# Two networks on one core: blocks joined, convolution products moved, and the last mixer's values made beside its scores

**Profile.** The page is one execution under the profiler, slowest core; times in us unless marked ns, Lnnn a source line. Parts: engine busy times, 40 slices in busy tenths (PEclk is TensorE's granted clock), DMA queues, the critical chain, the costliest instruction groups (busy, mean ns, idle before and its releaser), DMA issues. The chain is left out here.

```text
span 2700.0 us, 46670 instructions
## 1 busy us (share of the span) xinstructions
PE 2462.3 (91%) x18974; PEld 2333.8 (86%) x18974; DVE 1951.2 (72%) x3277; ACT 1449.4 (54%) x2632; POOL 12.8 (0%) x20
## 2 busy tenths in 40 slices
PE   7898999988989999799998979999988999977998
PEld 6688999977889999789998879997788999855997
DVE  5476788754867886668887768886459888757885
ACT  6444555355445553656744556746464674524663
POOL 0000000000000000000000000000000000000000
PEclk8799999988999999899999989999989999988999
DMA  5122668731135577214565624573334457611452
GB/s 212 47 94 104 225 222 303 302 110 60 66 142 216 210 307 297 96 46 141 195 258 219 233 84 155 199 297 108 141 111 172 149 195 296 264 63 63 173 199 82
DMA packets 63654, 462.91 MB, mean 171 GB/s; under 512 B 7184, under 2 KB 7376, under 8 KB 7504
## 3 DMA queue, kind: packets, MB, share of 16 engines
q1 hardware_dynamic: 63440, 459.92, 45.8%
HBM read 458.85 MB, written 1.05 MB: 170 GB/s over the span
## 5 line engine op out<-in xcount | busy, mean ns | idle before, releaser
L751 PE MATMUL psum<-arena_rounded,upper_rounded 128*128 128x256 f32 (+2 forms) x5112 | 1454.4, 285 | 123.4 <-PEq L652 40.4
L752 PE MATMUL psum<-arena_rounded,upper_rounded 128*128 128x256 f32 (+2 forms) x5112 | 1441.5, 282 | 0.0
L753 PE MATMUL psum<-arena_rounded,ring_rounded 128*128 128x256 f32 (+2 forms) x5112 | 1440.5, 282 | 0.0
L751 PEld LDWEIGHTS psum<-arena_rounded,upper_rounded 128*128 128x128 f32 (+2 forms) x5112 | 978.2, 191 | 143.0 <-issue 81.6
L567 DVE TENSOR_TENSOR ring_rounded<-ring,upper_rounded 128x1024 fp32r<-128x1024 f32 (+4 forms) x958 | 840.8, 899 | 356.8 <-ACT upper_rounded L558 352.3
L558 ACT ACTIVATE upper_rounded<-ring 128x1024 fp32r<-128x1024 f32 (+4 forms) x958 | 750.8, 795 | 587.1 <-PE psum L753 485.9
L752 PEld LDWEIGHTS psum<-arena_rounded,upper_rounded 128*128 128x128 f32 (+2 forms) x5112 | 981.9, 192 | 0.7 <-issue 0.5
L753 PEld LDWEIGHTS psum<-arena_rounded,ring_rounded 128*128 128x128 f32 (+2 forms) x5112 | 979.2, 192 | 0.0
L589 DVE SCALAR_TENSOR_TENSOR ada_sum<-ring,small,ada_sum 128x1024 f32<-128x1024 f32 x168 | 215.1, 1281 | 2.4 <-DMA ring<-stream_dram 1.1
L2482 DVE SCALAR_TENSOR_TENSOR arena<-psum,cols,arena 128x255 f32<-128x255 f32 (+1 forms) x352 | 153.3, 478 | 57.3 <-ACT arena L2449 54.2
L2449 ACT ACTIVATE arena<-psum,cols 128x256 f32<-128x256 f32 x176 | 89.4, 560 | 73.0 <-PE psum L753 73.0
(11 more groups left out here) (521 smaller groups left out, 2538.8 us busy)
## 6 DMA issues: line engine op xcount, KB each, us to landing
ring<-stream_dram SPq DMA_DIRECT2D x434, 1024.0 KB, 4.8
const<-const_dram SPq DMA_DIRECT2D x1, 1540.0 KB, 14.9
x<-x_dram SPq DMA_DIRECT2D x1, 1024.0 KB, 4.8
out_dram<-x SPq DMA_DIRECT2D x1, 1024.0 KB, 3.9
cols<-cols_dram SPq DMA_DIRECT2D x1, 978.0 KB, 11.7
const<-const_dram SPq DMA_DIRECT2D x1, 67.0 KB, 4.5
pos<-positions_dram SPq DMA_DIRECT2D x1, 64.0 KB, 6.0
cols<-cols_dram SPq DMA_DIRECT2D x1, 4.0 KB, 4.3
```

The costliest lines, as they stand in the source:

```text
L751: pe.matmul(out, upper, x[0][:, b.k, :], start=(b.k == 0), stop=False)
L752: pe.matmul(out, upper, x[1][:, b.k, :], start=False, stop=False)
L753: ins = pe.matmul(out, lower, x[0][:, b.k, :], start=False, stop=(b.k == nk - 1))
```

**Old kernel.**

- median of 3 runs: 2697.58 us (2695.21 to 2702.38)
- the profiled execution: 2701.74 us, span 2700.0 us
- TensorE matmul, busy: 2462.3 us (91%), 18974 instructions
- VectorE, busy: 1951.2 us (72%), 3277
- ScalarE, busy: 1449.4 us (54%), 2632
- mean granted TensorE clock: 0.952
- HBM read: 458.85 MB, 170 GB/s over the span

**Reference program.**

```python
def first_block(x, ...):
    for l in range(2):
        h = rms_norm(x, attn_norm[l])
        gate_cols, mla_cols, rwkv_cols, conv_cols = split(h @ w_in[l])
        o_a = mla_branch(mla_cols, ...) @ mla_w_o[l]
        o_b = rwkv7_branch(rwkv_cols, h, ...) @ rwkv_w_o[l]
        o_c = short_conv_branch(conv_cols, conv_w[l]) @ conv_w_o[l]
        g = sigmoid(gate_cols).reshape(1, 256, 3, 1024)
        x = x + (g[:, :, 0] * o_a + g[:, :, 1] * o_b + g[:, :, 2] * o_c) @ w_out[l]
        x = x + square(relu(rms_norm(x, mlp_norm[l]) @ w_up[l])) @ w_down[l]
    return x

def conformer_conv_module(h, ...):                 # mixer 0 of the second network
    u = glu(h @ w_pw1 + b_pw1)
    u = causal_dwconv(u, dw_w, dw_b)               # 31 taps, 1024 channels
    return silu(layer_norm(u, ln_g, ln_b)) @ w_pw2 + b_pw2

def stick_breaking_layer(h, w_qkv, w_out):         # mixer 3, 16 heads of 64
    q, k, v = heads(h @ w_qkv); q = q * 64 ** -0.5
    for t0 in (0, 128):
        t1 = t0 + 128
        z = einsum('bthd,bshd->bhts', q[:, t0:t1], k[:, :t1])
        valid = arange(t1)[None, :] < arange(t0, t1)[:, None]
        s = where(valid, softplus(z), 0.0)
        later = cumsum(s, axis=3, reverse=True) - s
        a = where(valid, exp(log_sigmoid(z) - later), 0.0)
        blocks.append(einsum('bhts,bshd->bthd', a, v[:, :t1]))
    return concatenate(blocks, axis=1) @ w_out

# every layer of the second network
    x = layer_norm(ALPHA * x + (1 + gate1) * mixer(x * (1 + scale1) + shift1))
    x = layer_norm(ALPHA * x + (1 + gate2) * conv_ffn(x * (1 + scale2) + shift2))
```

**Patch.**

- The recurrent block and the block of gates and feed-forward network become one block; from the second step on the gates wait until the branch's last projection is stored.
- Instead of two sets, one list of 140 semaphores is used from its two ends in turn; a block clears those that the one before it took.
- In the matrix inversion of the recurrent branch, transposes and the convolution's pieces stand between the two half products of a level instead of behind both.
- In the convolution module TensorE filters three tiles and VectorE five.
- The stick-breaking mixer's values, scores, weights, output split and output projection are one block; the value products stand among those of the groups, and the mask is an added constant ahead of softplus instead of multiplications behind softplus and behind the exponential.
- In the last normalization ScalarE applies gain and shift, and the result is written in four pieces within the same block.

The diff, changes of indentation alone left out, cut:

```diff
-            g["sb_out", i] = by_rounds(matrix("sb_w_out_2", (0,), D, tiles(0, KD)))
+            g["sb_out", i] = by_rounds(matrix("sb_w_out_2", (0,), D, tiles(0, KD)), TOGETHER)
...
-        "strict": np.concatenate([p < f, np.ones((P, P)), p < f], 1),
+        "strict": p < f,
+        "strict_add": np.concatenate([np.where(p < f, 0.0, NEG), np.zeros((P, P))], 1),
...
 def fused(chip):
-    used, other = chip.semaphores.sets[chip.semaphores.turn], chip.semaphores.sets[1 - chip.semaphores.turn]
-    chip.semaphores.turn = 1 - chip.semaphores.turn
-    with chip.nc.Block(no_gpsimd_drain=True) as block:
-        @block.gpsimd
-        def _(pool):
-            pool.sem_clear(range(other[0].num, other[-1].num + 1))
-        yield Stage(block, used)
+    sems = chip.semaphores
+    other = sems.last
+    st = Stage(None, sems.all if sems.turn == 0 else sems.all[::-1], other)
+    sems.turn = 1 - sems.turn
+    with chip.nc.Block(no_gpsimd_drain=True) as st.block:
+        if other:
+            @st.block.gpsimd
+            def _(pool):
+                pool.sem_clear(range(min(s.num for s in other), max(s.num for s in other) + 1))
+        yield st
+    sems.last = st.taken
...
-                if n == 1:
+                if b == 0 and n == 1:
...
-                if n >= 3:
+                if b == 0 and n >= 3:
                     pe.wait_ge(turned_copied, 2)
                     conv(pe, 2)
...
+    def banks_empty(pe, step):
+        if step:
+            pe.wait_ge(branches_stored, KD)
-        gated = project(chip, st, ("gates", l), KD, gates, per=3, x=h)
+    gated = project(chip, st, ("gates", l), KD, gates, per=3, x=h, entry=banks_empty)
...
 def first_layer(chip, l):
     mla_branch(chip, l)
-    rwkv_and_conv(chip, l)
-    merge_branches(chip, l)
+    with fused(chip) as st:
+        merge_branches(chip, st, l, rwkv_and_conv(chip, st, l))
...
-            for k in range(KD if not last else 0):
+            for k in range(KD):
                 act.wait_ge(normed, k + 1)
+                if last:
+                    act.activation(xs[:, k, :], xs[:, k, :], ACT.Identity, scale=gain[:, k:k + 1],
+                                   bias=shift[:, k:k + 1]).then_inc(lower_ready, 1)
+                    continue
...
+    if last:
+        @st.block.sync
+        def _(sp):
+            for n in range(KD // 2):
+                part = slice(2 * n * T, 2 * (n + 1) * T)
+                sp.wait_ge(lower_ready, 2 * (n + 1))
+                sp.dma_start(chip.out[:, part], chip.x[:, part]).then_inc(chip.out_written, 16)
+            sp.wait_ge(chip.out_written, 16 * (KD // 2))
...
-    on_pe, on_dve = (2, 3, 4, 7), ((0, 1), (5, 6))
+    on_pe, on_dve = (3, 5, 7), ((0, 1), (2, 4), (6,))
+    diagonals_by = (4, 8, 14, 20, 38, 56, 75, len(pe_taps))
...
-            taps(pe, 2 * TAPS_CC, 2 * TAPS_CC)
+            taps(pe, TAPS_CC + half, 2 * TAPS_CC - half)
...
-                inserts={8: lambda pe: taps(pe, 0, half), 10: lambda pe: taps(pe, half, TAPS_CC - half),
-                         12: lambda pe: taps(pe, TAPS_CC, half),
-                         14: lambda pe: taps(pe, TAPS_CC + half, TAPS_CC - half)})
+                inserts={10: lambda pe: taps(pe, 0, half), 12: lambda pe: taps(pe, half, TAPS_CC - half),
+                         14: lambda pe: taps(pe, TAPS_CC, half)})
...
 def stick_breaking(chip, i):
...
-    project_tokens(chip, ("sb_v", i), None, KD, lambda tt, n: v[:, tt, n * BANK:(n + 1) * BANK], x=h)
...
+            scores(0)
+            scores(1)
+            values(0, range(KD))
+            sums(0)
+            sums(1)
+            values(1, range(KD // 2))
+            pe.wait_ge(v_taken, NT)
+            weighted(0)
+            scores(2)
+            weighted(1)
+            scores(3)
+            values(1, range(KD // 2, KD))
+            sums(2)
+            sums(3)
+            pe.wait_ge(v_taken, 2 * NT)
+            weighted(2)
+            weighted(3)
...
+            def mask(g):
+                (z, _, t), ps = buffers[g % 2], scores_of(g)
+                dve.wait_ge(scores_ready, g + 1)
+                for part, add in masks:
+                    dve.scalar_tensor_tensor(part(z), part(ps), scale, add, ALU.mult, ALU.add).then_inc(masked, 1)
+                dve.wait_ge(masked, 2 * g + 2)
+                dve.scalar_tensor_tensor(t, z, -1.0, z, ALU.mult, ALU.max).then_inc(size_ready, 1)
...
+            mask(0)
+            mask(1)
+            softplus(0)
+            softplus(1)
+            w.dve(dve, begins + 1)
+            take_values(0)
+            exponents(0)
+            exponents(1)
+            w.dve(dve, last_of(0))
+            take(0)
+            mask(2)
+            take(1)
+            mask(3)
+            lower_of(0)
+            lower_of(1)
+            softplus(2)
+            softplus(3)
+            take_values(1)
+            exponents(2)
+            exponents(3)
+            w.dve(dve, last_of(1))
+            take(2)
+            take(3)
+            lower_of(2)
+            lower_of(3)
+        def entry(pe, step):
+            pe.wait_ge(out_taken, len(groups))
+        return ("sb_out", i), KD, chip.split(o_upper, o), lower_ready, entry
...
-        with stage(chip) as (block,):
-            @block.sync
-            def _(sp):
-                sp.dma_start(out, chip.x[:, :]).then_inc(chip.out_written, 16)
-                sp.wait_ge(chip.out_written, 16)
```

More of the change, by code:

```diff
@@ L875, in norm @@
[L875 to L928, removed]
-                                         ALU.mult, ALU.add).then_inc(centred, 1)
-            if center:
-                dve.wait_ge(centred, count)
-            def finish(j):
-                dve.wait_ge(scaled, j + 1)
-                after(chain, j)
-            for j in range(count):
-                dve.wait_ge(root_ready, j // n // 4 + 1)
-                source = dst if center else src
-                if bias:
-                    ins = dve.tensor_tensor(plain[:, j, :], source[:, j, :], rstd_of(j), ALU.mult)
-                else:
-                    ins = dve.scalar_tensor_tensor(dst[:, j, :], source[:, j, :], gain(j), rstd_of(j),
-                                                   ALU.mult, ALU.mult)
-                ins.then_inc(scaled, 1)
-                if j and after:
-                    finish(j - 1)
-            if after:
-                finish(count - 1)
@@ new lines, in _, with mix, epilogue @@
+    @st.block.vector
+    def _(dve):
+        if l:
+            dve.tensor_scalar(rest_v, chip.col(("v_mu", l), rows=R_MV), -1.0, 1.0, ALU.mult, ALU.add)
+        dve.tensor_scalar(rest, chip.col(("mu", l), 0, 8), -1.0, 1.0, ALU.mult, ALU.add).then_inc(rest_ready, 1)
+    def mix(names, act_more, dve_more):
+        def epilogue(block, s, banks, steps):
+            @block.scalar
+            def _(act):
+                for i, n in enumerate(names):
+                    s["act_step"](act, i)
+                    if n == "xwa":
+                        act.wait_ge(rest_ready, 1)
+                    act.wait_ge(s["ready"], s["through"](i))
+                    rows = mixed[n].shape[0]
+                    act.activation(mixed[n], banks(i)[0][0:rows], ACT.Identity,
+                                   scale=new_share(n)).then_inc(s["act_done"], 1)
+                    act_more(act, s, i)
+            @block.vector
+            def _(dve):
+                chain = Chain(dve, s["dve_chain"])
+                for i, n in enumerate(names):
+                    s["dve_step"](dve, i)
+                    rows = mixed[n].shape[0]
+                    dve.wait_ge(s["act_done"], i + 1)
+                    dve.scalar_tensor_tensor(mixed[n][:, 1:T], banks(i)[0][0:rows, 0:T - 1], old_share(n),
+                                             mixed[n][:, 1:T], ALU.mult, ALU.add).then_inc(s["free"], 1)
+                    dve_more(dve, chain, s, i)
+                s["ending"](dve)
+            return "act dve"
+        return epilogue
@@ new lines, in rwkv_and_conv, with _ @@
+    made = {name: chip.groups[name, l][-1].chunk.index + 1 for name, _, _ in loras}
+    @st.block.sync
+    def _(sp):
+        for name, _, _ in loras:
+            w.refill(sp, chip.groups[name, l])
+    @st.block.tensor
+    def _(pe):
+        for name, x, bank in loras:
+            if name == "w2":
+                pe.wait_ge(lora_in, 1)
+            if name == "v2":
+                pe.wait_ge(front_free, 3)
+            if name == "g2":
+                pe.wait_ge(lora_in, 2)
+            for p, b in enumerate(chip.groups[name, l]):
+                chip.wait_loaded(pe, b.unit)
+                pe.matmul(chip.bank(bank, T, at=p * T), chip.weight(b), x, start=True, stop=True).then_inc(w.used, 1)
@@ new lines, in _ @@
+    @st.block.scalar
+    def _(act):
+        for name, dst, bias, bank in [("w2", sw, "w0", 0), ("a2", a, "a0", 1)] + [("v2", share, "v0", 2)] * l:
+            act.wait_ge(w.used, made[name])
+            for p in range(N_PAIRS):
```

(203 more changed lines are left out.)

1176 lines of the change are left out of this document (486 added, 690 removed).

**Estimate beforehand.** It took a serial chain, with no engine full, to set the time in the last mixer, where the change acts most. Terms 35 + 8 + 3 + 1 - 1 = 46 us gave 2652 us, range 2638 to 2668.

**Outcome.** New time over old: 0.9823, so faster.

The kernel after takes 2652.39 us (median of 4 runs, 2649.55 to 2654.52), the kernel before 2699.98 us (4 runs, 2695.21 to 2705.18): a ratio of 0.9823, 95% interval 0.98 to 0.9845. It is 47.6 us faster.

The account below looks back on a forecast made before the run.

Parts of the forecast that it names:

- Last mixer: In the last mixer, value products fill TensorE's gaps and the chain shrinks from 104 to 67 us: 35 us gained.
- Block boundaries: At block starts TensorE waits for its sequencer, 4.9 us each without the longest; two boundaries go: 8 us gained.
- Convolution module: A 31-tap tile goes from TensorE to VectorE: 12 us more work against 6 of slack, 2 us lost or none.
- the way to slower: VectorE's extra taps and merged blocks' weight splitting hold TensorE up beyond the last mixer's gain: 2710 us; slower given 0.01.
- Inversion: Products moved inside the matrix inversion were said to be worth 1 us.
- End: At the kernel's end, ScalarE's half of the last step and the output in four pieces give 3 us.

**Why the prediction was right in its sum and wrong in its terms.**

The time was forecast as 2652 us and measured as 2652.39. The way and the size were right, but the closeness is luck, as errors of opposite sign met: the last mixer gave half of its term, the other parts gave more than theirs.

The main cause of the gain is that TensorE idles less: 38.4 of the 50.0 us between the two profiled executions are its idle time, most of it in the last mixer (43.7 to 19.3 us), where the value products now stand in the gaps of the chain. The rest is busy time: in the gates' stretches the products no longer run at half clock (83.2 to 75.5 us), and in the convolution module 13.4 us of products went to VectorE, while TensorE's idle time there rose from 17.6 to 21.4 us. The largest single part is the last mixer, and the joined blocks follow. With the mixer alone put back the kernel took 2667.74 us, and the mixer's stretch 188.8 us instead of 172.8; with the blocks alone apart it took 2664.03 us, and the gates' stretches 95.7 us instead of 83.1.

- **Last mixer, laid out as 35 us, measured 16.7.** The mechanism was right: the value products went into the gaps, and the wait ahead of the suffix sums fell from 26.0 to 1.7 us. The step that failed is the length of the new chain, laid out as 67 us instead of 104 with durations of the trace before, in which the scores ran at full clock. From the first score to the output projection it took 82.5 us, against 103.7 from the first value product before. In the kernel after, TensorE is granted 0.52 in the first 10 us of the block (the half level is 1.2 GHz, the full one 2.4), after an idle 3.02 us at the block's start, and 0.60 to 0.72 around the third and fourth group's scores. The first eight pairs of score products took 9.4 us; in the kernel before, behind the value products and an idle 1.10 us, they took 4.9. In all, TensorE worked at half clock for 27.3 us of the chain without a gap (2334.4 to 2348.0, 2375.3 to 2382.2 and 2385.6 to 2392.4 us); at the pace that the scores had in the kernel before, this work would have taken some 13 us less, an estimate. Products of no use, put in front of the first scores and ahead of the third and fourth group's, brought 1.00 from 2334 to 2348 us and made the mixer's stretch 6.0 us shorter. Another 1.8 us went when VectorE's last copies were put ahead of four weight splits of 4.63 us. Comparing the two traces, 2.8 us were lost beside the chain: the projection ahead of it grew by 0.8 and the output projection, which now works on four tiles in turn, from 25.0 to 27.0. Of 18.3 us short, these leave some 8 to 9 (0.9 of the 1.8 lies in the output projection and would count twice), which no run isolates; the half clock that was left with the added products may be part of it, which is not shown.
- **Block boundaries, laid out as 8 us, measured 14.0.** The wait for the sequencer was sized well: 40.4 us in seven became 32.1 in five, 4.15 each. Left out was what follows it: with the blocks apart TensorE is granted 0.50 and 0.65 in the 8 us at and behind the first layer's boundary, and 1.00 in the joined kernel; over both boundaries its busy time is 80.9 us against 75.5. The list of semaphores gives at most 1.4 us: with it kept and the blocks apart, 12.6 of the 14.0 us were gone.
- **Convolution module, laid out as 1 us lost, measured 9.6 won.** The step counted 12 us of VectorE's 31 extra taps against its 6.26 us of idle time at the end; that leaves 6 us, not the 2 or none that it stated nor the 1 in the sum, and it put down nothing for the products that leave TensorE, 13.4 us of its busy time. VectorE had idle time inside the module too: in the kernel before it was busy for 9.85 of the 20 us from 1150 to 1170, as the pair of tiles next in line was not there yet; the pair chosen now is there earlier, and VectorE begins its taps 55.3 us into the module instead of 80.3. And ScalarE was overlooked: it made 124 diagonals, evenly over the steps, ahead of the weight parts for which TensorE waited 6.1 us in one place. With the old tiles and only the late diagonals, 2.8 us of the 9.6 stay, so the moved tile is the larger part; what it gives without the late diagonals was not run. The hold-up by VectorE's extra taps that was named as the way to slower came as well: TensorE now waits 8.7 us in one place for VectorE's gated tile, and that costs less than the products that went.
- **Inversion, laid out as 1 us, measured 6.2.** The step gave no working for its 1 us and left out TensorE's waits for VectorE's additions, 5.8 us in all in the kernel before. With the old order put back, that wait and the 6.9 us between levels came back; 3 us a layer are won.
- **End, laid out as 3 us, measured 4.0.** The last computing instruction ends 2.6 us ahead of the end instead of 4.7, so 2.1 of the 4.0 us are the writing of the result; the other 1.9 lie in the last normalization, whose gain and shift ScalarE now applies. No run put this part back alone, so that these two changes cause it is argued and not shown.

With the added products the first scores ran at a granted clock of 1.00 instead of 0.52. The Trainium skill, page "TensorE: Matmul & The Clock Gate", section "What's actually happening", says that the throttled clock is the default and that activity lifts it; the trace agrees in this stretch. The last section has one in which TensorE was busy and the clock stayed low.

**What to carry to other kernels.**

Lay out a new chain with the clock that TensorE will have after each gap, not with the pace it has in dense stretches: here a stage rich in small products ran its first 13 us at half clock, and with 3 us of idle time ahead of it filled, the suffix sums behind those products began 16.2 us into it instead of 22.5. Before moving work between two engines, look at the idle time inside the stage and at the third engine that feeds both. And when a change has many parts, size each by its own stretch between common instructions: a good total can stand on wrong terms.

**What was not expected of the hardware.**

TensorE, busy without a gap, stayed at half clock. In the kernel after it worked 4.00 of 4.00 us from 2344 to 2348 us with a granted clock of 0.50, and the score products ahead had run for 9.4 us at that level; in the kernel before the same products, behind dense value products and 1.10 us of idle time, ran at 1.00 throughout (the first two groups, then the other two):

```profile
2384.00:2389.00 5.00, 4.62 (x31) 4.31 (x32) 1.74 (x2) 0.00 (x0) 0.00 (x0) 1.00 0.13 54
2424.00:2429.00 5.00, 5.00 (x34) 4.41 (x32) 3.17 (x3) 0.00 (x0) 0.00 (x0) 1.00 0.00 0
```

So the first two groups' scores kept the clock with which they were entered. It is not always kept: in the kernel after the clock also fell within the third group's scores, behind a gap of only 1.31 us:

```profile
2373.39 0.70 PE L3431 MATMUL psum<-arena 64*128 64x256 f32 x2 [1.31 <-DVE arena L3556]
```

Why the clock fell here and not behind the gap of 1.10 us was not tried.
